# Indexer products of a hybrid decoder layer: two heads in the two row halves of the array

### Which function is being tuned?

```python
def block(args):
    qb, qib, wb, start = args                 # Q_BLOCK = 128 queries, four blocks
    qi = qib.astype(f32).reshape(B, Q_BLOCK, IDX_HEADS, IDX_DIM)      # 8 heads of 64
    dots = jnp.einsum('bthd,bsd->bths', qi, kif) * (IDX_DIM ** -0.5)  # one key vector for all heads
    score = jnp.einsum('bth,bths->bts', wb.astype(f32) * (IDX_HEADS ** -0.5), jax.nn.relu(dots))
    score = jnp.where(causal[None], score, -jnp.inf)
    _, idx = lax.top_k(score, topk)
    ...
```

### What does the change do?

The query tiles are kept as whole tiles of two heads, one tile of high parts and one of low parts (`q_hi4`, `q_lo4`): even heads lie in rows 0 to 63, odd heads in rows 64 to 127. So a tile leaves its bank with one instruction of ScalarE and one of VectorE instead of two each. A pair of heads takes three passes (hi x hi, lo x hi, hi x lo), each of 64 rows, the even head's in the upper half and the odd head's in the lower half of the array, in turn; the product of the two low parts, which the two passes before contained, is left out. Two pairs are done behind every second quarter, in four banks (`dots_bank`) instead of two heads behind every quarter in two banks. The waits for the query tiles move to the pair that needs them.

```diff
--- before.py
+++ after.py
@@ -144,7 +144,7 @@
                 k_hi2, k_lo2 = (sb(n, [P, SEQ], F32R, s2) for n in ("k_hi2", "k_lo2"))
             q_lo_01 = sb("q_lo_01", [P, 2, SEQ], F32R, s)
             with ExitStack() as s2:
-                q_hl = sb("q_hl", [P, HEADS_I, SEQ], F32R, s2)
+                q_hi4, q_lo4 = (sb(n, [P, HEADS_I // 2, SEQ], F32R, s2) for n in ("q_hi4", "q_lo4"))
             q_hi_g1, q_lo_g1 = (sb(n, [P, 4, SEQ], F32R, s) for n in ("q_hi_g1", "q_lo_g1"))
             score = {b: sb(f"score{b}", [P, (b + 1) * P], stack=s) for b in range(1, TB)}
             wi_t = score[TB - 1][64:WKI, :]
@@ -225,6 +225,7 @@
         ps = [ctx.enter_context(nc.psum_tensor(f"bank{i}", [P, 512], F32)) for i in range(8)]
         proj_bank, log_bank, turn_bank, out_bank = ps[0:2], ps[2:4], ps[4:6], ps[6:8]
         kiwi_bank = out_bank[0]
+        dots_bank = log_bank + out_bank
         up_bank = log_bank + turn_bank
         y_bank = [out_bank + proj_bank, log_bank + turn_bank]
         t5_row = nc.dram_tensor("t5_row", [HEADS_B, T5W], F32).ap()
@@ -622,16 +623,21 @@
             def dots(i):
 
                 b, h = DOTS[i]
-                dst = log_slot(i)
+                pair = [dots_bank[(i + e) % 4] for e in range(2)]
                 if i == 0:
-                    for name in ("qi0", "qi1"):
-                        wait_proj_out(pe, name, 0)
-                        wait_proj_out(pe, name, 1)
                     pe.wait_ge(k_twice, 2)
+                if b == 1 and h % 2 == 0:
+                    wait_proj_out(pe, f"qi{h // 4}", h // 2 % 2)
+                if i >= 4:
+                    wait_log_out(pe, i - 4)
+                    wait_log_out(pe, i - 3)
                 n = (b + 1) * P
-                nc.tensor.matmul(dst[:, 0:n], q_hl[:, h, queries(b)], k_hi2[:, 0:n], start=True, stop=False)
-                nc.tensor.matmul(dst[:, 0:n], q_hl[:, h, queries(b)], k_lo2[:, 0:n],
-                                 start=False, stop=True).then_inc(log_full, 1)
+                for n_term, (q, k) in enumerate(((q_hi4, k_hi2), (q_lo4, k_hi2), (q_hi4, k_lo2))):
+                    for e in range(2):
+                        mm = nc.tensor.matmul(pair[e][:, 0:n], q[rows(e), h // 2, queries(b)], k[rows(e), 0:n],
+                                              start=(n_term == 0), stop=(n_term == 2))
+                        if n_term == 2:
+                            mm.then_inc(log_full, 1)
 
             def scores(i):
                 b, h = ITEMS[i]
@@ -755,8 +761,8 @@
 
                 if q == 8:
                     turn_wi()
-                for i in range(2 * (q - Q_DOTS), 2 * (q - Q_DOTS) + 2):
-                    if 0 <= i < len(DOTS):
+                for i in (2 * (q - Q_DOTS), 2 * (q - Q_DOTS) + 2):
+                    if 0 <= i < len(DOTS) and q % 2 == 0:
                         dots(i)
                 for i in attends_at(q):
                     attend(i)
@@ -859,9 +865,8 @@
                                          bias=bias[64:WKI, c:c + 1]).then_inc(wi_done, 1)
                     return
                 elif kind == "qi":
-                    for h in (2 * tile, 2 * tile + 1):
-                        nc.scalar.activation(q_hl[rows(h), h, :], proj_bank[i][rows(h), :], ACT.Identity,
-                                             bias=bias[rows(h), c:c + 1]).then_inc(q_hi_done, 1)
+                    nc.scalar.activation(q_hi4[:, tile, :], proj_bank[i][:], ACT.Identity,
+                                         bias=b_col).then_inc(q_hi_done, 1)
                     return
                 elif kind in ("qb", "kb"):
                     if name == "qb0" and i == 0:
@@ -901,7 +906,7 @@
                 if i >= 2:
                     act.wait_ge(relu_used, i - 1)
                 n = (b + 1) * P
-                nc.scalar.activation(relus[:, i % 2, 0:n], log_bank[i % 2][:, 0:n], ACT.Relu,
+                nc.scalar.activation(relus[:, i % 2, 0:n], dots_bank[i % 4][:, 0:n], ACT.Relu,
                                      scale=QSCALE).then_inc(log_out[i % 2], 1)
 
             def softmax_exp(i):
@@ -1198,12 +1203,11 @@
                     nc.vector.tensor_copy(k_hi2[64:P, :], k_hi2[0:64, :]).then_inc(k_twice, 1)
                 elif kind == "qi":
                     c = 2 * u + i
-                    for h in (4 * int(name[2]) + 2 * i, 4 * int(name[2]) + 2 * i + 1):
-                        dve.wait_ge(q_hi_done, h + 1)
-                        ins = nc.vector.scalar_tensor_tensor(
-                            out=q_hl[rows(h + 1), h, :], in0=proj_bank[i][rows(h), :], scalar=bias[rows(h), c:c + 1],
-                            in1=q_hl[rows(h), h, :].bitcast(F32), op0=ALU.add, op1=ALU.subtract)
-                    ins.then_inc(proj_out[i], 1)
+                    tile = 2 * int(name[2]) + i
+                    dve.wait_ge(q_hi_done, tile + 1)
+                    nc.vector.scalar_tensor_tensor(out=q_lo4[:, tile, :], in0=proj_bank[i][:], scalar=bias[:, c:c + 1],
+                                                   in1=q_hi4[:, tile, :].bitcast(F32), op0=ALU.add,
+                                                   op1=ALU.subtract).then_inc(proj_out[i], 1)
                 elif kind in ("qb", "kb"):
                     c, tile = 2 * u + i, 2 * int(name[2]) + i
                     hi_before = 4 * (2 * (tile // 2) + (kind == "kb")) + 2 * i
```

### What does the profiler show before the change?

One profiled execution on the slowest core, in us unless ns is written; L12 is line 12 of the kernel. 1 busy time (PEld: TensorE's weight loads), 2 busy tenths in 40 slices (PEclk: granted clock), 3 DMA queues, 4 the chain that ended last, 5 costly groups with the idle time before them and its releaser, 6 DMA issues.

```text
span 459.4 us, 7672 instructions
## 1 busy us (share of the span) xinstructions
PE 450.5 (98%) x2970; PEld 367.0 (80%) x2970; DVE 292.7 (64%) x557; ACT 223.1 (49%) x377; POOL 163.0 (35%) x161
## 2 busy tenths in 40 slices
PE   8999999999999999999999999999999999999993
PEld 6778888888888788888887887787788888888882
DVE  4445589999999853346989985871543241662286
ACT  5645445253345746294877474834774314341000
POOL 0444432583159813581004000000064454984000
PEclk9999999999999999999999999999999999999998
DMA  8808122256023720205020222022034222374022
GB/s 270 283 23 282 65 91 93 91 145 223 0 93 83 194 92 1 93 1 159 25 94 1 95 93 93 1 96 91 0 117 159 92 92 93 113 253 183 0 91 93
DMA packets 17156, 47.74 MB, mean 104 GB/s; under 512 B 2488, under 2 KB 4064, under 8 KB 17120
## 3 DMA queue, kind: packets, MB, share of 16 engines
q1 hardware_dynamic: 16880, 47.05, 31.3%
q10 hardware_dynamic: 240, 0.20, 0.1%
HBM read 43.04 MB, written 2.11 MB: 98 GB/s over the span
## 4 chain that ended last, share of the span: by engine, by line
PE 96%; DVE 1%; DMA 1%; ACT 1%; issue 0%; DVEq 0%; SPq 0%; ACTq 0%
PE bank L511 27%; PE bank L512 26%; PE bank L513 26%; PE bank L668 2%; PE bank L653 2%; PE bank L715 2%; PE bank L740 2%; PE bank L644 1%; PE bank L643 1%; DMA w_raw<-in_w_units 1%; PE bank L633 1%; PE bank L632 1%; PE bank L557 1%; PE bank L553 1%; PE bank L554 1%; PE bank L726 1%
## 5 line engine op out<-in xcount | busy, mean ns | idle before, releaser
L1637 POOL TENSOR_TENSOR w_lo<-w_raw,w_hi 128x512 fp32r<-128x512 f32 x92 | 122.0, 1354 | 162.3 <-ACT w_hi L825 162.3
L511 PE MATMUL bank<-x_hi,w_hi 128*128 128x512 f32 x336 | 133.4, 397 | 0.0
L512 PE MATMUL bank<-x_lo,w_hi 128*128 128x512 f32 x336 | 131.1, 390 | 0.0
L513 PE MATMUL bank<-x_hi,w_lo 128*128 128x512 f32 x336 | 131.0, 390 | 0.0
L511 PEld LDWEIGHTS bank<-x_hi,w_hi 128*128 128x128 f32 x336 | 63.1, 188 | 13.9 <-issue 0.8
L513 PEld LDWEIGHTS bank<-x_hi,w_lo 128*128 128x128 f32 x336 | 63.1, 188 | 13.7
L512 PEld LDWEIGHTS bank<-x_lo,w_hi 128*128 128x128 f32 x336 | 63.1, 188 | 12.0
L825 ACT ACTIVATE w_hi<-w_raw 128x1024 fp32r<-128x1024 f32 (+1 forms) x66 | 66.3, 1026 | 10.6 <-PE bank L513 5.5
L914 ACT ACTIVATE prob<-prob,nmax 128x128 f32<-128x128 f32 (+3 forms) x32 | 17.7, 554 | 41.6 <-DVE nmax L1289 41.5
L1265 DVE MAX8 best<-score 128x8 f32<-128x256 f32 (+2 forms) x48 | 26.8, 559 | 1.1
L1277 DVE COPY prob_t<-bank 128x128 f32<-128x128 f32 (+3 forms) x32 | 14.2, 485 | 19.0 <-PE bank L653 18.9
(11 more groups left out here) (205 smaller groups left out, 753.1 us busy)
## 6 DMA issues: line engine op xcount, KB each, us to landing
w_raw<-in_w_units SPq DMA_DIRECT2D x66, 512.0 KB, 4.7
out<-y_sb SPq DMA_DIRECT2D x8, 256.0 KB, 2.0
x_raw_hi<-in_x_t SPq DMA_DIRECT2D x4, 256.0 KB, 5.7
w_raw<-in_w_units SPq DMA_DIRECT2D x4, 256.0 KB, 6.0
x_raw_lo<-in_x_t SPq DMA_DIRECT2D x4, 256.0 KB, 6.2
t_turned<-t_row SPq DMA_DIRECT2D x1, 1024.0 KB, 9.7
q_hi_g<-q_hi_g SPq DMA_DIRECT2D x8, 128.0 KB, 3.9
x_res_hi<-in_x_tok SPq DMA_DIRECT2D x2, 512.0 KB, 5.0
```

The lines of the kernel that those rows point to most:

```text
L511: nc.tensor.matmul(dst, a_hi, b_hi, start=first, stop=False)
L512: nc.tensor.matmul(dst, a_hi, b_lo, start=False, stop=False)
L513: return nc.tensor.matmul(dst, a_lo, b_hi, start=False, stop=last)
L1637: nc.gpsimd.tensor_tensor(split_target(u, kiwi_lo, x_lo, w_lo)[:, k, :], raw(u)[:, k, :], split_target(u, kiwi_hi, x_hi, w_hi)[:, k, :].bi ...
```

### How long did it take before?

| | |
|---|---|
| time, median of 3 runs | 461.11 us (461.08 to 461.12) |
| profiled execution, its own time | 461.16 us |
| its span | 459.4 us |
| TensorE matmul busy | 450.5 us (98%), 2970 matmuls |
| VectorE busy | 292.7 us (64%) |
| ScalarE busy | 223.1 us (49%) |
| GpSimd busy | 163.0 us (35%) |
| mean granted clock of TensorE | 0.996 |

### What happened to the run time?

About level: a run takes 0.30% more time than it did.

The changed kernel takes 462.64 us (462.45 to 462.99) where the kernel before takes 461.10 us in the same comparison: ratio 1.0030, interval 1.0020 to 1.0039, so 0.9 to 1.8 us slower. It lies 0.14 us above the range that was given. In two of the experiments one execution was far slower (1652.71 and 2572.66 us) and is left out of the median.

A forecast was written before the change was run, and what follows sets the result against it. The prediction took TensorE to bound the kernel (96% of the span): 2.1 us saved by three passes instead of four, less 1.1 us for twelve changes of the array's division, gives 1.0 us saved, 460.1 us, range 458.8 to 462.5.

The forecast's parts named there:

- The two halves run side by side: In the indexer visits on TensorE, both row halves multiply at once: three passes' worth instead of four, 2.1 us saved.
- halves in turn: Indexer visits: halves one after the other, six passes instead of four, 5.3 us more with changes, 466.4 us; slower overall 0.23.
- weight loads that show: Indexer visits: six weight loads in a pair don't hide under 256 columns, about even; no chance of its own.
- 8.3 / 4 = 2.1 us: TensorE time of all indexer visits, 8.3 us; three passes instead of four save a quarter, 2.1 us.
- A change of the division costs 0.09 us: TensorE's array goes from whole to halved and back in six visits: 0.09 us each, twelve changes cost 1.1 us.
- the sum: TensorE in the indexer visits: 2.1 us saved less 1.1 us for changes, 1.0 us saved, 460.1 us.
- What the change does to VectorE and ScalarE lies off the path: Halved evictions of the query tiles on ScalarE and VectorE lie off TensorE's path and are worth nothing.

### Why was the prediction wrong?

Forecast was 460.1 us (458.8 to 462.5), 1.0 us faster; measured was 462.64 us against 461.10, 0.9 to 1.8 us slower. Main cause of the missing gain: entering and leaving the divided array costs 0.41 us per visit, 2.5 us in six, which is more than the 2.1 us that three passes instead of four save. Main cause of the slowdown: a wait of 0.95 us of TensorE for VectorE (1.06 us with the late start behind it), made by one VectorE instruction that met one of GpSimd and took 1.27 us instead of 0.29. Without that wait the changed kernel took 461.4 to 461.5 us, as long as the kernel before.

- **The two halves run side by side, and three passes take the time of three: right.** Both matmuls of a step run in 0.28 us with 256 columns, as one did before, and the steps are 0.12 us (256 columns) and 0.23 us (512) apart. The Trainium skill, TensorEngine Tiling (Array Packing), Tiling Modes, says that different tiles can load weights and multiply in parallel; the trace agrees. The feared cases, halves in turn or weight loads that show, did not occur: the saving of 8.3 / 4 = 2.1 us is real.
- **A change of the division costs 0.09 us, twelve of them 1.1 us: wrong, the term was mis-sized, and this is the step that turned the sum.** It was read from the first start behind one change in the old trace, into products on column halves. The second start is late too: in the changed kernel 0.32 and 0.33 us where 0.23 and 0.23 are usual going in, 0.32 and 0.34 coming out with 512 columns. So 0.2 us for each change, 2.5 us for six visits. With the same divided products in twelve visits instead of six the kernel took 463.9 us, 2.6 us (1.8 to 3.4) more than before and without any new wait. Against the changed kernel freed of its wait (461.4 us) that is 2.45 us for six visits more, 0.41 us each. With four heads to a visit but undivided passes it took 461.1 us, the time of the kernel before. The same page of the Trainium skill, Tiling Modes, says that changing the tiling mode drains TensorE; the late starts agree. The old trace held more than the 0.09 us: around those column-half products the two starts going in were 0.09 and 0.05 us late, the two coming out 0.10 and 0.06 (starts 138.45, 138.61, 138.72, 138.83, then 139.04 and 139.21), 0.30 us for the way in and out.
- **What the sum should have been.** With two pairs to a visit, a visit saves two passes: 0.46 us with 512 columns, 0.36 us with 384, 0.23 us with 256. Against 0.41 us it gains 0.05, loses 0.05 and loses 0.18 us; twice each, 0.36 us lost. Half as many visits give 0.16 us back. From the first visit to the last TensorE lost 0.19 us, by the two traces.
- **What the change does to VectorE and ScalarE lies off the path and is worth nothing: wrong.** VectorE was busy for 18.7 of the 20 us from 64 to 84 us before the change, and its eviction of a projection bank ended only 0.3 us before TensorE came for it (81.77 against 82.09). After the change it ended at 83.67, and the matmul that was due at 82.77 started at 83.72. Of the 1.90 us by which the eviction came later, 0.49 stood ahead of the first visit and 0.98 is a short add with two inputs in SBUF, which began while GpSimd was subtracting and ended 0.15 us behind GpSimd's instruction. The Trainium skill, SBUF — State Buffer, SBUF: two separate sides, says that VectorE and GpSimd share a pair of ports under an exclusive lock, taken for a whole instruction by the one that comes first, where VectorE's has two SBUF inputs and GpSimd's reads SBUF; the trace agrees, 1.27 us against 0.29. With undivided passes in the new visits the add began 0.03 us ahead of GpSimd's instruction and took 0.29 us. Before the change the same add started 0.36 us ahead of GpSimd's instruction and ended 0.07 us ahead of it. Four heads to a visit brought GpSimd's instruction 0.5 us forward against TensorE, the divided passes put the add 0.4 us back on top; with one pair behind every quarter, divided passes too, they stood 0.36 us apart as before. Why each moved was not tested.
- **That the add makes the wait is shown by moving it alone.** With the mask added behind the block's first head the wait was gone and the kernel took 461.47 us, with the changed kernel at 462.50 beside it: 1.0 us, and the eviction came 1.35 us earlier, 0.98 of it the stretch. That GpSimd's instruction is what stretches the add is read from their times in the traces; GpSimd's work itself was not moved. With one top-k round moved behind the eviction it was gone as well, 461.41 us; the same shift in the kernel before changed nothing (461.20 us, ratio 0.9995). So the change with either edit is as fast as the kernel before, and not faster.
- **Slower at all was given a chance of 0.23, and its strongest way was another** (halves in turn, 466.4 us). It came by two smaller amounts. The old trace held signs of both: the late second starts, and an eviction with 0.3 us to spare behind an add that ended 0.07 us ahead of GpSimd's work.

### What carries over to other kernels?

A divided array pays only where a visit saves more than its way in and out costs (here 0.23 to 0.46 us against 0.41). Price a change of the array's division over both starts that it delays, in and out, and compare it with what one visit saves, not with the sum over the kernel; collect more work in a visit (not run here), or leave the array whole. Where an engine off the critical path is nearly full, look up how much slack its evictions have and which of its instructions can meet GpSimd, since a shift of some tenths can stretch one of them fourfold.

### What did the runs show of the hardware that was not expected?

- The delay of a change of division is spread over two starts: about 0.1 us at the first instruction behind it and 0.1 us at the second, in both directions and with 256 to 512 columns alike. The second of them is not peculiar to it: it stands behind the wait for VectorE as well, where the division did not change (83.72 to 84.06, 0.34 us).
- Six weight loads of 64 rows by 128 columns for three steps of 256 columns stay hidden: the steps are 0.12 us apart, as with whole rows.
- A VectorE add of 128 x 128 took 0.29 us when it started 0.03 us ahead of a subtraction on GpSimd (1.42 us), and 1.27 us when it started 0.40 us into one (1.52 us).
